# A transformer layer on eight cores: the first layer norm in rows, its weights spread into banks, value heads in reverse

**Trace summary.** How to read it: one execution, slowest core, us unless ns; L and a number is a source line. 1 busy time by engine, 2 the same in 40 slices (tenths; PEclk the granted TensorE clock), 3 DMA queues, 4 the chain that set the end, 5 groups by cost and what they waited for, 6 DMA issues and landing times.

```text
span 573.8 us, 6157 instructions; the slowest of 8 cores (568.4 to 573.8 us)
## 1 busy us (share of the span) xinstructions
PE 492.2 (86%) x2178; PEld 352.8 (61%) x2178; DVE 472.6 (82%) x542; ACT 419.3 (73%) x541; POOL 1.2 (0%) x6
## 2 busy tenths in 40 slices
PE   4999999999998769999999998889787777777773
PEld 3878887799875456766666665656464444444442
DVE  3668876976799989999999998887787787778786
ACT  3568777845897779898999988767666576666672
POOL 0000000000000000000000000000000000000000
PEclk9999999999999969999999999998989999999998
DMA  8999999747999969999999999999999999999971
GB/s 250 337 332 343 336 342 341 240 180 268 294 344 338 340 234 298 346 348 339 346 346 328 341 345 340 348 344 331 339 346 337 349 342 335 341 343 339 349 251 39
DMA packets 25814, 181.15 MB, mean 316 GB/s; under 512 B 2868, under 2 KB 2868, under 8 KB 4280
## 3 DMA queue, kind: packets, MB, share of 16 engines
q1 hardware_dynamic: 25784, 180.76, 92.8%
HBM read 180.23 MB, written 0.52 MB: 315 GB/s over the span
## 4 chain that ended last, share of the span: by engine, by line
DMA 40%; DVE 33%; PE 19%; ACT 4%; issue 2%; SPq 1%; ACTq 0%
DMA raw<-w_down 35%; DVE parts L728 27%; DMA raw<-w_kv 5%; PE bank L1090 4%; ACT parts L394 2%; PE bank L1074 2%; PE bank L1075 2%; PE bank L1063 2%; PE bank L1065 1%; PE bank L1064 1%; PE bank L1082 1%; PE bank L1098 1%; SPq L352 1%; PE bank L1167 1%; DVE hid_t L1021 1%
## 5 line engine op out<-in xcount | busy, mean ns | idle before, releaser
L728 DVE TENSOR_TENSOR parts<-raw,parts 128x1024 fp32r<-128x1024 f32 x198 | 233.2, 1220 | 43.2 <-ACT parts L394 42.9
L394 ACT ACTIVATE parts<-raw 128x1024 fp32r<-128x1024 f32 x198 | 199.8, 1050 | 55.6 <-DMA raw<-w_down 43.3
L728 DVE TENSOR_TENSOR parts<-spare,parts 128x1024 fp32r<-128x1024 f32 x116 | 136.7, 1218 | 18.4 <-ACT parts L394 18.4
L1074 PE MATMUL bank<-parts,hid_t 128*128 128x512 f32 x256 | 114.8, 449 | 41.6 <-DVE parts L728 41.4
L394 ACT ACTIVATE parts<-spare 128x1024 fp32r<-128x1024 f32 x116 | 116.9, 1049 | 28.2 <-DMA spare<-w_down 18.3
L1074 PE MATMUL bank<-parts,h_t 128*128 128x512 f32 x256 | 111.5, 435 | 11.2 <-DVE parts L728 8.7
L1074 PEld LDWEIGHTS bank<-parts,hid_t 128*128 128x128 f32 x256 | 49.2, 192 | 92.7 <-DVE parts L728 74.1
L1075 PE MATMUL bank<-parts,hid_t 128*128 128x512 f32 x256 | 102.7, 401 | 0.0
L1075 PE MATMUL bank<-parts,h_t 128*128 128x512 f32 x256 | 102.0, 398 | 0.0
L1074 PEld LDWEIGHTS bank<-parts,h_t 128*128 128x128 f32 x256 | 48.7, 190 | 49.0 <-DVE parts L728 26.7
L1075 PEld LDWEIGHTS bank<-parts,hid_t 128*128 128x128 f32 x256 | 49.5, 193 | 6.6
(11 more groups left out here) (177 smaller groups left out, 509.6 us busy)
## 6 DMA issues: line engine op xcount, KB each, us to landing
raw<-w_down SPq DMA_DIRECT2D x42, 1024.0 KB, 33.9
raw<-w_up SPq DMA_DIRECT2D x37, 1024.0 KB, 19.6
spare<-w_up SPq DMA_DIRECT2D x27, 1024.0 KB, 18.5
spare<-w_down SPq DMA_DIRECT2D x21, 1024.0 KB, 33.8
spare<-w_o SPq DMA_DIRECT2D x9, 1024.0 KB, 7.3
raw<-w_o SPq DMA_DIRECT2D x7, 1024.0 KB, 20.3
raw<-w_kv SPq DMA_DIRECT2D x6, 1024.0 KB, 25.7
raw<-w_uq SPq DMA_DIRECT2D x6, 1024.0 KB, 25.3
```

Source lines behind the costliest of these rows:

```text
L394: act.activation(high, landed_cols, ACT.Copy).then_inc(hi_made, 1)
L728: dve.tensor_tensor(low, landed_cols, high.bitcast(f32), ALU.subtract).then_inc(lo_made, 1)
L1074: pe.matmul(bank[:, b, :], left(x[:, k, :, :]), hi(u)[:, cols], start=start and i == 0, stop=False, skip_group_check=True)
```

**Timings so far.**

| | us |
|---|---|
| time, median of 2 runs (574.45 to 574.80) | 574.62 |
| profiled execution, its own time | 575.61 |
| its span on the slowest core (cores: 568.4 to 573.8) | 573.8 |
| VectorE busy (82%) | 472.6 |
| TensorE matmul busy (86%) | 492.2 |
| ScalarE busy (73%) | 419.3 |
| q1, share of 16 DMA engines' time | 92.8% |

**Task.**

```python
cq, ckv, k_rope = split(x @ w_in);  cq, ckv = rms_norm(cq, q_norm), rms_norm(ckv, kv_norm)
q, kv = cq @ w_uq, ckv @ w_ukv                     # per head: nope 128 + rope 64; nope 128 + value 128
o = causal_softmax_attention(q, k, v, 192 ** -0.5)  # rope on the last 64 of q and k
h = layer_norm(ALPHA * x + o @ w_o, ln_g[0], ln_b[0])
h = layer_norm(ALPHA * h + square(relu(h @ w1)) @ w2, ln_g[1], ln_b[1])
```

**Modification.** The first layer norm applies gain and bias in rows, as the last one does: the four rows of weights are loaded to partitions 0, 32, 64 and 96 of `norm_rows` (two partitions each, one for either half of a token's row) and spread to all partitions by a product with `sel` into banks 2 to 5, from which VectorE reads them; the last layer norm does the same, without the copy to `ln2_bc`. The transposes then give `h` itself, and a copy and a subtraction per bank make the parts of `h_t`. VectorE takes unit 2 C_UP + 1 ahead of the layer norm and unit 2 C_UP + 2 behind the first of these subtractions. The places of `ln2_bc` and `ln2_in` stay spare areas to the end. The value heads are taken from the last pair to the first, and so the areas of `o_lat` come free from the last to the first.

```diff
+norm_rows = at("norm_rows", area_x, [P, COLS])
 spares = (...
-          (area_k + 16 * KB, (scored, TT), scored_at, C_UP + 20),
+          (area_k + 16 * KB, (scored, TT), scored_at, N_CHUNKS),
...
-          (area_q, (used, 2 * C_UV + 2), 23, C_UP + 4),
-          (area_q + 8 * KB, (used, 2 * C_UV + 4), 23, C_UP + 16),
-          (area_q + 16 * KB, (used, 2 * C_UV + 6), 23 + 1, C_UP + 32),
-          (area_q + 24 * KB, (used, 2 * C_UV + 8), 23 + 2, C_UP + 48),
+          (area_q + 24 * KB, (used, 2 * C_UV + 2), scored_at, C_UP + 48),
+          (area_q + 16 * KB, (used, 2 * C_UV + 4), scored_at, C_UP + 32),
+          (area_q + 8 * KB, (used, 2 * C_UV + 6), scored_at + 1, C_UP + 16),
+          (area_q, (used, 2 * C_UV + 8), scored_at + 2, C_UP + 4),
...
-          (area_k + 30 * KB, (lo_made, 2 * (C_WO + 12)), 38, C_UP + 20))
+          (area_k + 30 * KB, (lo_made, 2 * (C_WO + 12)), 38, N_CHUNKS))
 # SyncE, behind the issue of chunk n
-if n == C_UP + 34:
-    sp.wait_ge(lo_made, 2 * (C_UP + 21))
-    sp.wait_ge(h_lo, 4)
-    sp.dma_start(ln2_in[0:2, :], ln2_rows[0]).then_inc(ln2_loaded, 16)
-    sp.dma_start(ln2_b[0:2, :], ln2_rows[1]).then_inc(ln2_loaded, 16)
+if n in (C_WO + 22, C_UP + 24):
+    if n == C_WO + 22:
+        sp.wait_ge(uv_folded, 4)
+    else:
+        sp.wait_ge(rows_spread, 4)
+    for i in range(4):
+        sp.dma_start(norm_rows[32 * i:32 * i + 2, :], ln_rows[n > C_UP + 6, i]).then_inc(rows_loaded, 16)
 # ScalarE, behind root_rows(0)
-norm_rows()
-act.wait_ge(h_transposed, 1)
-... (gain and bias of bank 0 into h_raw, then the high parts of h_t)
-split(2 * C_UP + 3)
+def keep_turned(g):
+    act.wait_ge(h_transposed, g + 1)
+    act.activation(turned_part(g, 0), turned(g), ACT.Copy).then_inc(h_hi, 1)
+keep_turned(0)
+split(2 * C_UP + 3)
+keep_turned(1)
...
-for i in range(2):
-    act.wait_ge(ln2_spread, i + 1)
-    act.activation(ln2_bc[:, i, :, :], bank[:, 2 * i:2 * i + 2, :], ACT.Copy).then_inc(ln2_kept, 1)
 # VectorE
 def gain_half(half):
-    dve.scalar_tensor_tensor(out=z_low[:, half, :], in0=z[:, half, :], scalar=moments[:, 0:1], in1=ln2_bc[:, 0, half, :],
+    dve.scalar_tensor_tensor(out=z_low[:, half, :], in0=z[:, half, :], scalar=moments[:, 0:1], in1=bank[:, 2 + half, :],
                              op0=ALU.subtract, op1=ALU.mult).then_inc(out_gained, 1)
+def norm_rows_of(n):
+    dve.wait_ge(stats_swapped, n + 1)
+    link(dve.bn_aggr(moments, stats[:, :, :].rearrange("p c s -> p (c s)")))
+    variance(ln_stat, moments[:, 1:2], 1.0, LN_EPS)
+    dve.wait_ge(rows_spread, 4 * n + 4)
+    gain_half(0)
+    inv_root_one(ln_stat, 4 + n)
+    dve.wait_ge(scale_made, 4 + n)
+    for half in range(2):
+        dve.wait_ge(out_gained, 2 * n + half + 1)
+        dve.scalar_tensor_tensor(out=z[:, half, :], in0=z_low[:, half, :], scalar=ln_stat[4], in1=bank[:, 4 + half, :],
+                                 op0=ALU.mult, op1=ALU.add).then_inc(out_made, 1)
+        if half == 0:
+            gain_half(1)
...
-split(*range(u + 8 * q + 6, u + 8 * q + (11 if q < 3 else 9)))
+split(*range(u + 8 * q + 6, u + 8 * q + (11 if q < 3 else 10)))
 add_quarter(0, 3)
-scale_rows(0)
-split(2 * C_UP + 1, 2 * C_UP + 2)
-... (gain and bias of bank 1 into h_raw, then the low parts of h_t)
-split(2 * C_UP + 3)
+norm_rows_of(0)
+def keep_turned(g):
+    dve.wait_ge(h_hi, g + 1)
+    dve.tensor_tensor(turned_part(g, 1), turned(g), turned_part(g, 0).bitcast(f32), ALU.subtract).then_inc(h_lo, 1)
+keep_turned(0)
+split(2 * C_UP + 2, 2 * C_UP + 3)
+keep_turned(1)
 # TensorE
-l_hi, l_lo = (o_lat[:, i, f, part, :, :] ...)
+l_hi, l_lo = (o_lat[:, PAIRS - 1 - i, f, part, :, :] ...)
+def spread_rows(n, i):
+    pe.wait_ge(rows_loaded, 64 * (n + 1))
+    part = slice(32 * i, 32 * i + 2)
+    pe.matmul(bank[:, 2 + i, :], sel[part, :], norm_rows[part, :], start=True, stop=True).then_inc(rows_spread, 1)
 # TensorE, output projection, behind unit i of quarter q
+if q >= 2 and i in (3, 6):
+    spread_rows(0, 2 * (q - 2) + (i == 6))
 # TensorE, up projection
-if j == 0 and i % 2 == 0:
-    pe.wait_ge(h_lo, i // 2 + 1)
+if j == 0 and i % 4 == 0:
+    pe.wait_ge(h_lo, i // 4 + 1)
```

More of the change, by code:

```diff
@@ L70 @@
 T_IDENT, T_FOLD, T_MASK, T_COSQ, T_SINQ = 0, 128, 320, 448, 512
-T_ROPE, T_LN, T_SEL = 576, 1088, 1120
+T_ROPE, T_SEL = 576, 1088
 T_RMS = T_SEL + 128
@@ L101, in take_turns, with mla_mlp_program @@
     return places
-def mla_mlp_program(nc, w_x, w_kv, w_q, w_uq, w_uk, w_uv, w_o, w_up, w_down, table_in, gain_rows, ln2_rows, out):
+def mla_mlp_program(nc, w_x, w_kv, w_q, w_uq, w_uk, w_uv, w_o, w_up, w_down, table_in, gain_rows, ln_rows, out):
     f32, f32r = mybir.dt.float32, mybir.dt.float32r
@@ L178, in mla_mlp_program @@
         z = at("z", area_k + 4 * KB, [P, 2, COLS])
-        z_n = at("z_n", area_k, [P, 2, COLS])
-        h_raw = at("h_raw", area_k + 4 * KB, [P, KD, OWN])
         h_t = at("h_t", area_k + 8 * KB, [P, KD, 2, OWN], f32r)
@@ L184, in mla_mlp_program @@
         relu_sq = at("relu_sq", area_k + 29 * KB, [P, 4, OWN])
-        ln2_in = at("ln2_in", area_k + 30 * KB, [P, 2 * COLS])
-        ln2_b = at("ln2_b", area_k + 34 * KB, [P, 2 * COLS])
-        ln2_bc = at("ln2_bc", area_k + 16 * KB, [P, 2, 2, COLS])
+        norm_rows = at("norm_rows", area_x, [P, COLS])
         ident, fold = table[:, T_IDENT:T_IDENT + P], table[:, T_FOLD + OWN:T_FOLD + 2 * OWN]
@@ L193, in mla_mlp_program @@
         rope_k = table[:, T_ROPE:T_ROPE + S]
-        ln_gain, ln_bias = table[:, T_LN:T_LN + KD], table[:, T_LN + KD:T_LN + 2 * KD]
         gain_q = table[:, T_RMS:T_RMS + KL]
-        sel = table[0:2, T_SEL:T_SEL + P]
+        sel = table[:, T_SEL:T_SEL + P]
         kv_stat, cq_stat = [small[:, 4 * i:4 * i + 4] for i in range(5)], [small[:, 20 + i:21 + i] for i in range(5)]
@@ L211, in mla_mlp_program @@
         hi_made, lo_made, used = sem("hi_made"), sem("lo_made"), sem("used")
-        table_loaded, gain_loaded, ln2_loaded = sem("table_loaded"), sem("gain_loaded"), sem("ln2_loaded")
+        table_loaded, gain_loaded, rows_loaded = sem("table_loaded"), sem("gain_loaded"), sem("rows_loaded")
         alpha_hi, alpha_lo, ones_made = sem("alpha_hi"), sem("alpha_lo"), sem("ones_made")
-        ln2_spread, ln2_kept = sem("ln2_spread"), sem("ln2_kept")
+        rows_spread = sem("rows_spread")
         kv_done = sem("kv_done")
@@ L240, in mla_mlp_program @@
         z_shifted, z_made, z_measured = sem("z_shifted"), sem("z_made"), sem("z_measured")
-        stats_swapped, z_scaled, z_normed = sem("stats_swapped"), sem("z_scaled"), sem("z_normed")
-        h_transposed, h_made_act, h_made_dve = sem("h_transposed"), sem("h_made_act"), sem("h_made_dve")
+        stats_swapped, h_transposed = sem("stats_swapped"), sem("h_transposed")
         h_hi, h_lo = sem("h_hi"), sem("h_lo")
@@ L320, in columns_of, with turned, turned_part @@
             return landed_cols, hi(u), lo(u)
+        def turned(g):
+            return bank[:, g, :].rearrange("p (j s n) -> p s j n", j=4, s=2)
+        def turned_part(g, part):
+            return h_t[:, :, part, :].rearrange("p (s g j) n -> p s g j n", s=2, g=2)[:, :, g, :, :]
         def both_halves(x):
@@ L362, in _ @@
                     sp.dma_start(gain_kv[:, :], gain_rows).then_inc(gain_loaded, 16)
-                if n == C_UP + 34:
-                    sp.wait_ge(lo_made, 2 * (C_UP + 21))
-                    sp.wait_ge(h_lo, 4)
-                    sp.dma_start(ln2_in[0:2, :], ln2_rows[0]).then_inc(ln2_loaded, 16)
-                    sp.dma_start(ln2_b[0:2, :], ln2_rows[1]).then_inc(ln2_loaded, 16)
+                if n in (C_WO + 22, C_UP + 24):
[5 more added lines that the diff above has]
+                        sp.dma_start(norm_rows[32 * i:32 * i + 2, :], ln_rows[n > C_UP + 6, i]).then_inc(rows_loaded, 16)
             for half in range(2):
-                sp.wait_ge(out_made, half + 1)
+                sp.wait_ge(out_made, 2 + half + 1)
                 sp.dma_start(out[:, COLS * half:COLS * half + COLS], z[:, half, :]).then_inc(stored, 16)
@@ L629, in root_rows @@
                 act.activation(ln_stat[1], ln_stat[0], ACT.Sqrt).then_inc(root_made, 1)
[L631 to L634, removed]
             u = 2 * C_WO
@@ L692, in _ @@
             u = 2 * C_DOWN
-            split(*range(u + 8, u + 16))
-            for i in range(2):
-                act.wait_ge(ln2_spread, i + 1)
-                act.activation(ln2_bc[:, i, :, :], bank[:, 2 * i:2 * i + 2, :], ACT.Copy).then_inc(ln2_kept, 1)
-            split(*range(u + 16, u + 32))
+            split(*range(u + 8, u + 32))
             for q in range(1, QUARTERS):
@@ L959, in add_quarter @@
                 if n:
-                    dve.wait_ge(z_normed, 2)
+                    dve.wait_ge(h_transposed, 2)
                 dve.tensor_tensor(to[half], of[half], low[half], ALU.add).then_inc(z_made, 1)
@@ L969, in gain_half @@
             def gain_half(half):
```

(39 more changed lines are left out.)

**Predicted.** The prediction took the transfers to bound the kernel, so only idle DMA time could be gained: 1.4 us from the layer norm and some 3 us from the buffers, 574.6 - 4.4 = 570.2 us, range 566.8 to 574.0.

**After the run.** Faster: a run takes 0.76% less time than it did.

| | before | after |
|---|---|---|
| time, median of the same session (10 and 11 runs) | 575.81 us | 571.24 us |
| ratio of the times, 95% interval | | 0.9924 (0.9903 to 0.9944) |
| profiled execution, its own time; span of the slowest core | 575.61; 573.8 | 573.11; 570.9 |
| spans of the cores | 568.4 to 573.8 | 563.6 to 570.9 |

By the ratio the kernel became 4.4 us faster (0.76% of 575.81; the two medians differ by 4.57). The page after, slowest core (core 7; before it was core 4), has nearly the same busy shares, and the transfers show the difference: the two dull slices 14 and 15 of before (234 and 298 GB/s, counted from 0) are 346 and 335.

The account below looks back on a forecast made before the run.

Parts of the forecast that it names:

- What bounds the kernel: Whole kernel: transfers set the end; only idle DMA time can be gained, 4.4 us from 208 to 230 us.
- What would fill it: DMA gap at the first layer norm, all buffers held full: 1.4 us from the norm, some 3 us from spare buffers.
- the reversed heads: Value heads taken in reverse: only let the area with the longest use come free first; counted as nothing.
- The kept buffers: Two spare areas used to the end, not given up at chunk C_UP + 20: cover the remaining idle time, some 3 us.
- The layer norm: First layer norm, before the up projection: transposes about 0.6 us later, first product at about 206.4 us, 1.4 us sooner.
- way to the other side: Output projection: spreading products and small transfers delay TensorE, pause lengthens, about 577 us; chance of slower by over 2%: 0.02.
- The last layer norm: Layer norm at the end of the kernel: keeps its passes, about 0.0 us.

**Why the total was right and both of its terms were wrong.**

The prediction was 574.6 - 4.4 = 570.2 us, with 1.4 us from the layer norm and some 3 us from two buffers kept longer; measured were 571.24 us after and 575.81 before. The main cause of the measured outcome (ratio 0.9924, -4.4 us): with the value heads taken in reverse, the two areas that can be used longest come free first, and this moves two 1 MB transfers ahead of a transfer on which SyncE waits. The reversed heads alone give 0.9922 (0.9910 to 0.9935) on one chip and 0.9952 (0.9923 to 0.9981) on another; the whole change without them gives 1.0003 (0.9974 to 1.0033).

- What bounds the kernel: right. The prediction said that the transfers set the end and that the gain can only be idle time of the DMA near the first layer norm, 22 x 0.20 = 4.4 us on the slowest core. All of this idle time went (share 0.80 to 1.00 from 208 to 230 us), and 4.4 us were gained. The sum came out right because its terms had been cut to this limit, "what is left of the 4.4 us", and the limit was about right. That the two numbers agree so closely is luck: over the eight cores the share before was 0.76 to 0.88, which is 2.6 to 5.3 us of idle time, and the interval of the ratio allows a gain of 3.2 to 5.6 us.
- What would fill it: wrong. The prediction said of the reversed heads "I give that nothing". They were the whole. The failed step lies before it: "the pause of the first layer norm has left all buffers full". They were not full. Two areas of the kernel before were free from about 198 us, when the output projection ended, but SyncE issues in order, and the transfer in front waited until 210.40 us for a slot whose chunk is split behind the layer norm. With those two areas merely taken up two places earlier, and nothing else changed, the kernel before took 0.9940 of its time (0.9912 to 0.9967), and the share rose to 1.00. The Trainium skill, page "Perfetto Trace Analysis", section "DMA Instruction — HWDGE (DVE, Sync)", states that the sequencer goes through the semaphore wait of a DMA instruction itself and is free for the next one only after its issue. The trace agrees: no issue between 193.45 and 210.40 us, though two places were free from about 198 us on.
- The kept buffers, some 3 us: wrong, nothing. From the bytes moved the prediction saw rightly that the transfers were near chunk C_UP + 20 = 63 at the pause. But a spare area takes a new chunk only when its turn comes; these two get theirs at chunks 74 and 76. With the two areas given up at chunk 63 as before, the changed kernel took 0.9953 of the time of the kernel before (0.9924 to 0.9981), and the gap stayed closed.
- The layer norm, the first product of the up projection 1.4 us sooner: wrong, about 0.1 us sooner. The direction was right for the norm itself, which took 7.6 us in place of 9.6 from the shift (the copy of the last quarter out of its bank) to the first product. Of this the prediction had the start wrong: it put the transposes 0.6 us later behind three passes, but two passes stand ahead of them, one beside the square root, and they begin 5.05 us behind the shift in place of 5.11. But the shift comes 1.9 us later, so the product starts at 207.6 us in place of 207.7 (medians over the cores). The missing term is the four spreading products, 1.05 us each, two of them on the chain of waits, which the prediction counted only in its way to the other side. The shift comes at 200.0 to 200.9 us in the four traces with the new layer norm and at 197.7 to 198.7 in the four without it (medians over the cores); the products were not taken out by themselves. That even a product 2 us sooner would have brought little once the transfers ran without a pause is argued and was not measured.
- The last layer norm, 0.0: right. Its passes take 744 and 748 ns with an operand from a bank, 744 and 752 with that operand from SBUF.

**What to carry to other kernels.**

Idle time of the DMA beside a pause of the engines does not show that buffers are full: read which transfer the issuing queue waits for, and whether those behind it have places that are already free. Where one queue issues in order, sort the places by when they come free, not by when they were last filled; two places in the order were worth 0.5 to 0.8% here, as much as the whole change of which they were a part. Work taken off a compute engine gave nothing by itself in this kernel, where the transfers set the end: with the new layer norms but without the reversed heads ScalarE was busy for 413.7 us in place of 419.3, and the ratio was 1.0003.

**What was not expected of the hardware.**

A VectorE pass over 128x512 float32 with one operand in a bank and one in SBUF took 744 to 748 ns, as much as with both in SBUF (744 to 752), so the copies from banks could be saved at no price. The Trainium skill, page "VectorE: DVE Perf Modes", section "The TRN2 errata — SBUF-src ops pay a fixed extra latency per instruction", lists a fixed 120 cycles for a bank as source against 58 for SBUF; for an operation with one operand of each, these traces show no such difference.

A float32 product of only two rows by 512 columns took TensorE 1.05 us on the chain, as long as four to five products with 128 rows, which follow one another every 0.23 us.
